# Identity products around the routing, a later scatter, and a reordered end in a mixture-of-experts layer

**Trace summary.** The page is one execution under the profiler, slowest core; times in us unless marked ns, Lnnn a source line. Parts: engine busy times, 40 slices in busy tenths (PEclk is TensorE's granted clock), DMA queues, the critical chain, the costliest instruction groups (busy, mean ns, idle before and its releaser), DMA issues.

```text
span 1170.8 us, 17922 instructions
## 1 busy us (share of the span) xinstructions
PE 1092.0 (93%) x6929; PEld 501.9 (43%) x6930; DVE 313.4 (27%) x772; ACT 159.6 (14%) x348; POOL 30.7 (3%) x72
## 2 busy tenths in 40 slices
PE   7999999999999999999999999999999999999996
PEld 6546775444444444333333343443334333333332
DVE  2286664421122211111111111211111111111113
ACT  4222102211111111111111111111111111111112
POOL 2310002000000000000000000000000000000000
PEclk9999999899999999999999999999999999999999
DMA  9999473599999999999999879999999999999995
GB/s 354 363 370 380 153 289 110 187 407 429 430 428 427 428 429 428 429 427 429 429 429 427 363 287 418 429 428 429 429 427 429 428 428 429 428 427 430 428 429 211
DMA packets 51444, 452.49 MB, mean 386 GB/s; under 512 B 4120, under 2 KB 4336, under 8 KB 26816
## 3 DMA queue, kind: packets, MB, share of 16 engines
q1 hardware_dynamic: 49600, 447.76, 91.9%
q0 software_dynamic: 1712, 4.42, 1.3%
q10 hardware_dynamic: 112, 0.04, 0.0%
HBM read 451.14 MB, written 1.05 MB: 386 GB/s over the span
## 4 chain that ended last, share of the span: by engine, by line
PE 57%; DMA 34%; DVE 6%; issue 1%; ACT 0%; SPq 0%; DVEq 0%; ACTq 0%
DMA ring_gu<-in_w_gu_dram 33%; PE bank L1640 27%; PE bank L1666 11%; PE bank L1424 4%; PE bank L1238 4%; PE bank L1625 3%; DVE gu_b L1173 2%; PE bank L1319 2%; PE bank L1488 2%; DMA ring<-in_w_ada_dram 2%; PE bank L1655 1%; DVE gu_c L1180 1%; DVE act_st L1190 1%; PE bank L1696 1%; PE bank L1280 1%
## 5 line engine op out<-in xcount | busy, mean ns | idle before, releaser
L1640 PE MATMUL bank<-ring_gu,xs 128*64 128x512 f32 x2112 | 480.2, 599 | 18.7 <-DMA ring_gu<-in_w_gu_dram 18.3
L1640 PEld LDWEIGHTS bank<-ring_gu,xs 128*64 128x64 f32 x2112 | 147.7, 137 | 311.7 <-issue 257.1
L1666 PE MATMUL bank<-ring_dn,act_st 128*64 128x512 f32 x1056 | 233.9, 594 | 40.5 <-DVE act_st L1190 40.5
L1666 PEld LDWEIGHTS bank<-ring_dn,act_st 128*64 128x64 f32 x1056 | 87.3, 137 | 161.9 <-issue 161.9
L1157 DVE TENSOR_SCALAR pick<-slot_no,item_pos 128x128 bf16<-128x128 f32 x66 | 18.7, 284 | 412.4 <-PE bank L1696 412.4
L568 ACT ACTIVATE put<-bank 128x256 f32<-128x256 f32 x33 | 12.7, 384 | 682.3 <-PE bank L1696 682.3
L1165 DVE SCALAR_TENSOR_TENSOR y_tok<-bank,slot_w,g2h 128x512 f32<-128x512 f32 x33 | 24.8, 750 | 213.9 <-PE bank L1666 213.9
L1173 DVE TENSOR_TENSOR gu_b<-bank,bias_e 128x512 f32<-128x512 f32 x66 | 45.4, 688 | 117.9 <-PE bank L1655 117.9
L1625 PE MATMUL bank<-y_tok,put 64*128 64x512 f32 x264 | 65.6, 615 | 0.9 <-DVE y_tok L1165 0.9
L1616 PE MATMUL bank<-pick,hn_parts 128*128 128x64 bf16 x1632 | 54.3, 194 | 0.8 <-DVE pick L1109 0.8
L1616 PEld LDWEIGHTS bank<-pick,hn_parts 128*128 128x128 bf16 x1632 | 53.7, 99 | 1.3 <-DVE pick L1109 0.9
(11 more groups left out here) (284 smaller groups left out, 579.5 us busy)
## 6 DMA issues: line engine op xcount, KB each, us to landing
ring_gu<-in_w_gu_dram SPq DMA_DIRECT2D x128, 2048.0 KB, 22.4
ring_dn<-in_w_dn_dram SPq DMA_DIRECT2D x64, 2048.0 KB, 21.4
ring<-in_w_ada_dram SPq DMA_DIRECT2D x12, 2048.0 KB, 20.4
ring<-in_w_in_dram SPq DMA_DIRECT2D x6, 2048.0 KB, 20.2
ring<-in_w_out_dram SPq DMA_DIRECT2D x2, 2048.0 KB, 11.2
ada_bias<-in_b_ada_dram POOLq DMA_DIRECT2D x8, 256.0 KB, 6.4
h<-in_x_dram SPq DMA_DIRECT2D x2, 512.0 KB, 4.1
ctx_rows<-in_ctx_dram SPq DMA_DIRECT2D x2, 512.0 KB, 7.0
```

What stands on the lines that cost most here:

```text
L1640: ins = pe.matmul(gu_ps[n][h * TOK:(h + 1) * TOK, :], xs[:, GU_K * j + c, :], cols.rearrange("p (a b) -> p a b", b=8)[:, :, 4 * h:4 * h + ...
L1666: ins = pe.matmul(dn_ps[h * TOK:(h + 1) * TOK, :], act_st[:, DN_K * n + c % 2 * 2 + c // 2, :], ring_dn[:, n, c, h * NT:(h + 1) * NT], sta ...
```

**Starting point.**

| what | value |
|---|---|
| time, median of 3 (range) | 1169.35 us (1168.52 to 1169.78) |
| the profiled execution: its time, its span | 1172.63 us, 1170.8 us |
| TensorE busy, VectorE, ScalarE | 93%, 27%, 14% of the span |
| DMA rate in most slices of the expert loop | 427 to 430 GB/s |
| DMA rate in the two slices around the expert with two items | 363 and 287 GB/s |
| period of an item, from one fourth gate/up tile (603.23 us) to the next (632.60 us) | 29.37 us |
| the second item of one expert, first gate/up tile 676.64 us to 704.39 us | 27.75 us |
| last scatter begins; last VectorE row product begins, and takes for both halves | 1161.84 us; 1166.94 us, 1.41 us |

**Reference program.**

```python
logits = xt @ router_w + router_b
top_val, top_idx = lax.top_k(logits, 4)
weights = softmax(top_val)
...
gu = x_pad[tok] @ w_gu[e] + b_gu[e]                # 1024 -> 2048
gate = minimum(gu[:, 0::2], 7.0)
up = clip(gu[:, 1::2], -7.0, 7.0)
act = (up + 1.0) * (gate * sigmoid(1.702 * gate))
y_slot = act @ w_dn[e] + b_dn[e]                   # 1024 -> 1024
y[tok] += y_slot * weight
...
out = rms_norm(h + g2 * y, final_norm_w)
```

**Modification.** Four parts. (1) `keep_busy`, which multiplies the 128x128 identity with itself and throws the result away, is called with one product behind the second router logits, three behind the last residual product, ahead of the rank products, and three ahead of the first gather. (2) In the loop the scatter of the previous item moves from behind the first gate/up tile to between the flips and the gather; `turn_ps` moves to bank 2, and ScalarE copies `put` after both sigmoids and after a new semaphore `put_free`. (3) The final mean's VectorE steps are interleaved. (4) The stores of the right half columns are issued by ScalarE.

```diff
-        turn_ps = bank[3]
+        turn_ps = bank[2]
...
@@ sync @@
             for t in range(2):
-                for h in range(2):
-                    sp.wait_ge(f_step, 2 * t + h + 1)
-                    sp.dma_start(out[0, t * P:(t + 1) * P, h * NT:(h + 1) * NT], fin_y[:, t, h * NT:(h + 1) * NT])\
-                        .then_inc(stored, 16)
+                sp.wait_ge(f_step, 2 * t + 1)
+                sp.dma_start(out[0, t * P:(t + 1) * P, 0:NT], fin_y[:, t, 0:NT]).then_inc(stored, 16)
...
@@ scalar @@
-                act.wait_ge(turned, i + 1)
-                copy(put[:, :], turn_ps[:, 0:SEQ]).then_inc(put_ready, 1)
-                copy(slot_w[:, :], turn_ps[:, SEQ:SEQ + 1]).then_inc(slot_w_ready, 1)
                 rows(0)
                 rows(1)
                 sigmoid(0)
+                sigmoid(1)
+                act.wait_ge(turned, i + 1)
+                if not isinstance(i, int):
+                    act.wait_ge(put_free, i)
+                copy(put[:, :], turn_ps[:, 0:SEQ]).then_inc(put_ready, 1)
+                copy(slot_w[:, :], turn_ps[:, SEQ:SEQ + 1]).then_inc(slot_w_ready, 1)
                 act.wait_ge(gathered, i + 2)
                 xs_out()
-                sigmoid(1)
...
+            for t in range(2):
+                act.wait_ge(f_step, 2 * t + 2)
+                act.dma_start(out[0, t * P:(t + 1) * P, NT:D], fin_y[:, t, NT:D]).then_inc(stored, 16)
@@ vector: the final mean @@
+            half_bias(0)
+            inverse(0)
+            final_rows(0, 0)
+            half_bias(1)
+            final_rows(0, 1)
+            inverse(1)
+            final_rows(1, 0)
+            final_rows(1, 1)
@@ tensor @@
-            def keep_busy(n):
+            def keep_busy(n, b=6):
 
                 for _ in range(n):
-                    pe.matmul(bank[6][:, 0:P], ident[:, :], ident[:, :], start=True, stop=True)
+                    pe.matmul(bank[b][:, 0:P], ident[:, :], ident[:, :], start=True, stop=True)
...
             logits(1)
+            keep_busy(1, 3)
             after_read(pe, "logits1")
             token_base(1, 1)
+            keep_busy(3, 3)
...
@@ scatter @@
+                if not last:
+                    ins.then_inc(put_free, 1)
@@ item @@
                 else:
-                    pe.wait_ge(put_ready, i)
-                    pe.wait_ge(y_s, i)
-                    scatter(False)
                     gate_up(1)
                     gate_up(2)
+                    pe.wait_ge(y_s, i)
...
                 gate_up(3)
+                flip(0)
+                flip(1)
+                if not first:
+                    pe.wait_ge(put_ready, i)
+                    scatter(False)
+                pe.wait_ge(pick_ready, 2 * i + 4)
+                gather()
                 pe.wait_ge(put_ready, i + 1)
                 pe.wait_ge(slot_w_ready, i + 1)
-                flip(0)
-                flip(1)
-                pe.wait_ge(pick_ready, 2 * i + 4)
-                gather()
                 down(0)
                 down(1)
 
+            keep_busy(3, 3)
             pe.wait_ge(pick_ready, 2)
```

More of the change, by code:

```diff
@@ L365, in hybrid_layer @@
             sem(n) for n in ("gu_biased", "gate_clamped", "up_clamped", "sigmoid", "gated", "act_ready"))
+        put_free = sem("put_free")
         scattered, turned, put_ready, slot_w_ready = (
@@ L1216, in _, with half_bias @@
             dve.wait_ge(l_fin, 16)
-            for t in range(2):
+            def half_bias(t):
                 dve.wait_ge(f_sq, 2 * t + 2)
@@ L1220, in _, with inverse @@
                     .then_inc(f_bias, 1)
+            def inverse(t):
                 dve.wait_ge(f_root, t + 1)
@@ L1223, in _, with final_rows @@
                 dve.wait_ge(f_inv, t + 1)
[L1224 to L1227, removed]
+            def final_rows(t, h):
+                cols = slice(h * NT, (h + 1) * NT)
+                dve.scalar_tensor_tensor(out=fin_y[:, t, cols], in0=acc[2 * t + h][:, :], scalar=rstd_f[:, t:t + 1],
+                                         in1=fin_n[:, cols], op0=ALU.mult, op1=ALU.mult).then_inc(f_step, 1)
+            half_bias(0)
[6 more added lines that the diff above has]
+            final_rows(1, 1)
         @block.tensor
```

**After the run.** Change in run time: -0.37%.

| | before | after |
|---|---|---|
| time, median of 20 runs (range) | 1170.72 us (1166.66 to 1173.46) | 1165.90 us (1164.11 to 1167.84) |
| ratio, 95% interval | | 0.9963 (0.9955 to 0.9971) |
| the profiled execution: its time, its span | 1172.63 us, 1170.8 us | 1165.89 us, 1164.1 us |
| DMA rate in the two slices around the expert with two items | 363 and 287 GB/s | 350 and 305 GB/s |
| TensorE busy; its idle time ahead of the down products | 93%; 40.5 us | 94%; 1.1 us |

The change makes the kernel faster by 0.37% (0.29 to 0.45%), which is 4.3 us of 1170.7 (3.4 to 5.3). The two profiled executions lie further apart, by 6.7 us of span; they are two draws out of ranges several us wide. They are good for saying where time went, and the ratio for saying how much.

What follows compares the result with a forecast made beforehand. The weight stream bounds the expert loop (29.37 us per item); routing sets when it restarts. 1169.35 - 3.5 + 0.3 + 0.7 - 0.4 - 0.1 = 1166.35, rounded up to 1166.6 us, range 1165.1 to 1169.9.

Steps and rivals of the forecast that it cites:

- the starting value: Time of the kernel before, 1169.35 us, from which the forecast's sum subtracts its gains.
- the forecast's main term: Routing: identity products hold TensorE's clock, saving 3.5 us at gather, first gate/up tile and small products; up to 0.3 us delay.
- The last item: Tail: later scatter puts 1.92 us ahead of the down products, removes 1.23 us of wait; 0.7 us lost.
- The expert with two items: Loop, two-item expert: 0.7 us paid, 1.2 us back when the down slots are freed; about 0.4 us gained.
- the one that I forecast at 1.2 us: Two-item expert: 1.2 us comes back when the down slots are freed.
- The final mean: Kernel's end: reorder leaves VectorE equally busy; 0.1 us gained together with the split store queue.
- The split of the stores: Kernel's end: split store queue, given 0.1 us together with the final mean's reorder.
- My strongest way to the other side: Routing clock falls as before; identity products and later down products only add: 1170.2 us; slower given 0.06.

**Why the prediction was right, and which step was mis-sized.**

I forecast 1166.6 us and a gain of 2.75 us from 1169.35; the kernel took 1165.90 us, and the gain is 4.3 us (3.4 to 5.3) by the ratio. The direction and the range hold; the gain was forecast at about two thirds of what it is, and one step of the sum was wrong. That the time itself came within 0.7 us is in part luck: the starting value was the median of three runs, 1.4 us below the median of all 20 (1170.72 us), and this offset most of the gain that the forecast missed.

**The main cause is TensorE's clock in the routing.** In the profile before, it stood at 1.2 GHz from 212 to 222 us, behind short products with few columns and waits of under a microsecond, and it now stays at 2.4 GHz. With the identity products alone the kernel gained 3.4 us (2.1 to 4.7). This was the forecast's main term, 3.5 us less up to 0.3 us of delay. The trace has 3.87 us: 1.16 us at the gather, 2.05 us at the first gate/up tile, 0.66 us on the way to the gather, the last with 0.17 us of delay already in it. Its size came from one profile, with a fall of 10 us; in two other traces without identity products the fall lasted 7 us, and in these the products would save 2.9 us. The gain reaches the end undiminished because the first expert slot is freed sooner and the whole weight stream, which sets the period of the loop, moves with it. The Trainium skill, "TensorE: Matmul & The Clock Gate", section "Part 1: The HAM clock gate", describes two states of the clock, 1.2 and 2.4 GHz, and says that what the gate goes by runs free, not reset by the start of a kernel. The traces agree: their rows stand at 0.50 or 1.00, and between the two only where the level changes, and in the same routing the clock fell 3.6 us behind the start of the second logits products in one trace (211.8 us) and 6.7 us behind it in another (213.7 us).

**The last item.** I said that the later scatter puts 1.92 us between the last gate/up tile and the down products and takes away 1.23 us of wait, so 0.7 us are lost. The trace has 0.74 us. Right.

**The expert with two items: the step that failed.** I put its net gain at 0.4 us: 0.7 us paid, since its first item ends later, and about 1.2 us given back when the down slots are freed. The payment was right: from the fourth tile of its first item to the refill request it was 18.45 us and is 19.21 us. What comes back was mis-sized, since one of its two parts was left out. The stretch from that request to the last item took 465.60, 465.09, 466.42 and 465.12 us in the four traces with the scatter in its old place (mean 465.56), and 463.01 and 463.00 us in the two with the new one: 2.55 us, so net 1.8 us and not 0.4. Over both stretches together the four took 920.74 to 923.00 us (mean 921.99) and the two 919.96 and 920.43, so by the spread of the four the 1.8 us are uncertain by about half a microsecond.

I looked only for the stream's dip at the down slots. There is another at the second gate/up slot: its refill was asked 5.53 us behind the first, longer than the 4.90 us that a tile takes, because the scatter stood between the two. The landing of the restarted stream's first down tile shows what each is worth. Behind the first refill request it landed at 29.9 us in the mean with the scatter in its old place, at 28.4 us with the scatter behind the third tile, which closes the dip at the second slot alone, and at 27.3 us with the whole change, whose down slot was asked 19.54 us behind the first request for 20.88. So the dip that I left out is worth 1.5 us (one trace against four that spread by 1.4 us) and the one that I forecast at 1.2 us is worth 1.1. From this landing to that of the last item's fourth tile the stream took 435.5 to 435.7 us in every trace. Why the dips cost more than the bytes missing in them (0.5 and 1.0 us) isn't shown.

**The final mean.** I gave it 0.1 us, holding VectorE to be busy throughout. It was not: its second reciprocal waited 0.42 us for ScalarE's root, which waited for a bias queued behind two row products, though the half sum it needs was there. From the last scatter to the last row product the time fell from 5.10 to 4.59 us: 0.5 us. The split of the stores gave nothing (2.45 and 2.47 us to the end).

The corrected sum: 3.4 us (clock) + 1.8 us (two-item expert) - 0.7 us (last item) + 0.5 us (mean) = 5.0 us, within the measured interval of 3.4 to 5.3. The loop and the end without the identity products measured 2.0 us (0.7 to 3.3), where these terms give 1.6. My strongest way to the other side, that the products aren't enough and the clock falls as before, didn't happen: the lowest of the 20 executions of the changed kernel had a mean clock of 0.996, while 24 of 29 before were at 0.995 or below.

**What to carry to other kernels.**

Read the granted clock in every stretch of many small products: in the profile before, TensorE was busy for 0.66 to 1.00 of each microsecond from 208 to 212 us, with no wait over 0.34 us, and its clock still fell to half at 211.8 us. A fall just ahead of the first instruction that restarts a saturated stream delays the whole stream (3.9 us for a fall of 10 us here). A few large products whose result is thrown away, put where the engine waits anyway, cost next to nothing there (0.17 us here).

Where a transfer stream sets the period, work taken off TensorE is worth something only where the stream isn't ahead: at a restart and at the tail. At a restart look at the distance between the requests for consecutive slots against the time of one tile; at the tail look at what stands between the last landing and the end. The same move can gain at one and lose at the other, as here (1.8 us gained, 0.7 us lost) and as with the scatter behind the third tile (1.5 us gained, twice 1.2 us lost, 0.9 us slower by the median, though not clear of noise).

**What the runs showed of the hardware.**

Four identity products around the last residual product left the mean granted clock above 0.995 in 10 of 11 executions, and three ahead of the first gather in 9 of 12, though the other place's waits stayed open; in the kernel before it was so in 5 of 29 executions and in 3 of 22. I had expected only those ahead of the fall to count.

The clock still falls once in each of the seven traces, between 25 and 31 us. These windows of the kernel after show it. TensorE is busy in all of them, but was busy for only 0.60 to 0.87 of the microseconds from 21 to 27 us, and not at all from 24 to 25 us. It was the same before, and the change doesn't touch it:

```profile
27.00:28.00 1.00, 1.00 (x6) 0.45 (x3) 0.00 (x0) 0.00 (x0) 0.00 (x0) 0.64 1.04 381
28.00:29.00 1.00, 1.00 (x3) 0.48 (x2) 0.00 (x0) 0.00 (x0) 0.00 (x0) 0.50 1.05 385
...
30.00:31.00 1.00, 1.00 (x3) 0.35 (x2) 0.00 (x0) 0.00 (x0) 0.00 (x0) 0.65 1.09 395
```

Executions of one kernel spread by 7 us before (1166.66 to 1173.46) and by 4 us after (1164.11 to 1167.84). Part of this goes with the mean granted clock: of 29 further runs of the kernel before, the 24 at 0.995 or below took 1170.8 us in the mean, the 5 above it 1168.2 us.
